# Hybrid attention and Mamba-2 layer: three of four groups of bf16 transposes go from TensorE to transposing DMAs

### What is the reference?

```python
def reference(x, ...):                      # one layer, x (16, 2048, 1024)
    u = rms_norm(h, norm_pre_mix)
    q, k, v, qi, ki, wi, z, xbc, dt = split(u @ w_in)
    ki = layer_norm(ki)
    attn = sparse_attention(q, k, v, qi, ki, wi * IDX_HEADS ** -0.5, rel_bias)
        # score = sum_h w relu(qi . ki), causal; each query keeps its top 256 keys;
        # 8 heads of 64, 2 kv heads, T5 relative bias, softmax
    ssd = ssd_mixer(z, xbc, dt, ...)
        # causal conv of width 4 on x/B/C, SiLU; chunked scan, chunk 128, 8 heads of 64,
        # 2 groups, state 128; y * silu(z); RMS norm per group of 256
    h = h + rms_norm(concat(attn, ssd) @ w_out)
    f = rms_norm(h) @ w_mlp_up              # 1024 -> 4096
    h = h + rms_norm(square(relu(f)) @ w_mlp_down)
    return h
```

### Which lines change?

The input norm's output, the mixer's B and the mixer's normed output are transposed by DMAs that ScalarE issues, SBUF to SBUF, with no PSUM and no copy: two of 128x1024, one of 128x512 and two of 128x512 for a pair. Each issue stands behind a wait for the ScalarE instruction that wrote its source. The input norm's DMA is issued in AN, right after the norm, and stage A loses its first two steps. B's is issued in S between the second and third of the four activations that make B and C. The mixer norm's is issued in X. The second norm keeps its transposes on TensorE. The order of stages in the mix changes, the position of U, D and X around the turn of a sequence too, and one store is issued earlier. Renamed semaphores are left out of the diff.

```diff
--- before.py
+++ after.py
@@ -342,7 +342,7 @@
     c32, x32 = [flat(Hn_sb)[0:24, q * 256:(q + 1) * 256] for q in range(2)]
     t16 = flat(yoff_sb).bitcast(BF16)[0:24, 0:256]
 
-    B_tok = take(BF16, [128, 2, 256])
+    B_tok = take(BF16, [128, 2, 2, 128])
     H_sb = take(F32, [128, 8, 64])
     Hbf = take(BF16, [128, 8, 64])
 
@@ -469,21 +471,21 @@
 
     def s_mix(po, pa, p, pf):
 
-        o, a, t, s = cut("O", po, 5), cut("A", pa, 13), cut("O2", po, 2), cut("S", p, 6)
+        o, a, t, s = cut("O", po, 5), cut("A", pa, 13)[2:], cut("O2", po, 2), cut("S", p, 6)
         go, gf = cut("GO", po, 1), cut("GF", pf, 1)
-        return (s[0:1] + a[0:1] + s[1:3] + a[1:2] + s[3:4] + gf + o[0:4] + a[2:4] + go + a[4:5] + s[4:5]
-                + a[5:10] + s[5:6] + a[10:12] + o[4:5] + a[12:13] + t[0:2])
+        return (s[0:4] + gf + o[0:4] + a[0:1] + go + a[1:3] + s[4:5] + a[3:9] + o[4:5] + a[9:10] + s[5:6]
+                + t[0:1] + a[10:11] + t[1:2])
 
     def s_X(p, lo, hi):
-        return cut("X", p, 20)[lo:hi]
+        return [x for x in cut("X", p, 20)[lo:hi] if x[2] % 10 != 9]
 
     order = []
     for p in range(NP + 2):
         pa = p + 1 if p + 1 < NP and not first(p + 1) else -1
         up, dn = cut("U", p - 2, 16), cut("D", p - 2, 16)
         if first(p) or p >= NP:
-            order += weave(s_AT(p - 1), weave(up, s_X(p - 1, 0, 10)) + weave(dn[0:8], s_X(p - 1, 10, 19))
-                           + cut("AN", p, 2) + dn[8:16])
+            order += weave(up[0:10], s_X(p - 1, 0, 10))
+            order += weave(s_AT(p - 1), up[10:16] + weave(dn[0:8], s_X(p - 1, 10, 19)) + cut("AN", p, 2) + dn[8:16])
             order += s_X(p - 1, 19, 20) + cut("F", p - 2, 1)
             order += s_mix(p - 1, p if p < NP else -1, -1, p - 2)
             order += s_I(p) + cut("T", p, N_TCUT) + cut("AN", pa, 2) + cut("SN", p, 1)
@@ -606,7 +608,7 @@
     def tensor(e):
         pe = Queue(e)
         a_free = [(v_setup, 1)] * 4
-        b_free = [(a_xb, 0)] * 4
+        b_free = [(v_setup, 0)] * 4
         taken = [0]
 
         def weights():
@@ -639,17 +641,9 @@
             return mm
 
         def stage_A(p, k):
-            if k < 2:
-                pe.wait_ge(a_xb, 2 * p + k + 1)
-                pe.wait_ge(*b_free[k])
-                pT = bb(k).bitcast(BF16)
-                for kc in range(8):
-                    mm = e.transpose(out=pT[:, kc * 128:(kc + 1) * 128], in_=xb[:, k, kc * 128:(kc + 1) * 128],
-                                     identity=ident_bf)
-                mm.then_inc(p_xT, 1)
-                b_free[k] = (a_uT, 2 * p + k + 1)
-            elif k < 4:
-                pe.wait_ge(a_uT, 2 * (p + 1))
+            if k < 4:
+                for a in range(2):
+                    pe.wait_ge(d_uT[a], 16 * (p + 1))
                 pe.wait_ge(*b_free[k - 2])
                 pe.wait_ge(a_win, 9)
                 w = weights_in(p, k)
@@ -810,14 +804,6 @@
                                       start=True, stop=True)
                 mm.then_inc(p_GT, 1)
                 a_free[2] = (a_GT, p + 1)
-                pe.wait_ge(*a_free[0])
-                pT = ab(0).bitcast(BF16)
-                for a in range(2):
-                    for g in range(2):
-                        mm = e.transpose(out=pT[:, (2 * a + g) * 128:(2 * a + g + 1) * 128],
-                                         in_=BCT[:, g, a * 128:(a + 1) * 128], identity=ident_bf)
-                mm.then_inc(p_B, 1)
-                a_free[0] = (a_B, p + 1)
 
         def stage_X(p, k):
             a, u, k = k // 10, 2 * p + k // 10, k % 10
@@ -856,28 +842,14 @@
                 mm.then_inc(p_y, 1)
                 b_free[lo] = (a_y, u + 1)
             elif k == 5:
-                pe.wait_ge(a_B, p + 1)
+                pe.wait_ge(d_B, 16 * (p + 1))
                 pe.wait_ge(o_Xd, u + 1)
                 pe.wait_ge(*b_free[hi])
                 for g in range(2):
-                    mm = e.matmul(out=bb(hi)[:, g * 256:(g + 1) * 256], lhsT=B_tok[:, a, g * 128:(g + 1) * 128],
+                    mm = e.matmul(out=bb(hi)[:, g * 256:(g + 1) * 256], lhsT=B_tok[:, g, a, :],
                                   rhs=Xd_sb[:, 4 * g:4 * g + 4, :], start=True, stop=True)
                 mm.then_inc(p_H, 1)
                 b_free[hi] = (a_Hn, u + 1)
-            elif k == 9:
-                pe.wait_ge(a_gn, 2 * (u + 1))
-                if a == 0:
-                    pe.wait_ge(*b_free[lo])
-                    pT = bb(lo).bitcast(BF16)
-                    b_free[lo] = (a_mixS, u + 1)
-                else:
-                    pe.wait_ge(*a_free[1])
-                    pT = ab(1).bitcast(BF16)
-                    a_free[1] = (a_mixS, u + 1)
-                for c4 in range(4):
-                    mm = e.transpose(out=pT[:, c4 * 128:(c4 + 1) * 128], in_=ssd_tok[a][:, c4 * 128:(c4 + 1) * 128],
-                                     identity=ident_bf)
-                mm.then_inc(p_ssdT, 1)
 
         def stage_O(p, k):
             if k == 4:
@@ -885,7 +857,8 @@
             cg, nh = k // 2, k % 2
             w = weights().rearrange("p (a b) -> p a b", a=4)
             pe.wait_ge(o_mixA, 2 * (p + 1))
-            pe.wait_ge(a_mixS, 2 * (p + 1))
+            for a in range(2):
+                pe.wait_ge(d_mixS[a], 16 * (p + 1))
             for a in range(2):
                 if cg == 0:
                     pe.wait_ge(*b_free[2 * a + nh])
@@ -978,7 +951,7 @@
         def stage_AN(p, a):
             u = 2 * p + a
             act.wait_ge(d_x, 16 * max(u + 1, 2))
-            act.wait_ge(p_xT, u - 1)
+            act.wait_ge(d_uT[a], 16 * p)
             src = xt1 if u == 1 else xt
             act.wait_ge(p_hnT, 2 * turned_before(p))
             e.activation(out=xb[:, a, :], in_=src, func=AF.Square, accum_out=ss[:, a:a + 1]).then_inc(a_xnorm, 1)
@@ -989,15 +962,12 @@
             e.activation(out=rstd[:, a:a + 1], in_=sd[:, a:a + 1], func=AF.Exp, scale=-0.5).then_inc(a_xnorm, 1)
             act.wait_ge(a_xnorm, 3 * u + 3)
             e.activation(out=xb[:, a, :], in_=src, func=AF.Copy, scale=rstd[:, a:a + 1]).then_inc(a_xb, 1)
+            act.wait_ge(a_xb, u + 1)
+            act.wait_ge(p_z, 2 * p)
+            e.dma_start_transpose(out=uT[:, :, a * 128:(a + 1) * 128], in_=xb[:, a, :]).then_inc(d_uT[a], 16)
 
         def stage_A(p, k):
-            if k < 2:
-                act.wait_ge(p_xT, 2 * p + k + 1)
-                act.wait_ge(p_z, 2 * p)
-                e.activation(out=uT[:, :, k * 128:(k + 1) * 128],
-                             in_=bb(k).bitcast(BF16).rearrange("p (a b) -> p a b", a=8),
-                             func=AF.Copy).then_inc(a_uT, 1)
-            elif k < 4:
+            if k < 4:
                 c = 2 * (k - 2)
                 act.wait_ge(p_q, 2 * p + k - 1)
                 act.wait_ge(p_qk, AU[2 * (p - 1)] if p >= 2 else 0)
@@ -1110,6 +1080,10 @@
                     act.wait_ge(p_BC, 2 * p + c4 // 2 + 1)
                     e.activation(out=BCT[:, c4, :], in_=ab(2 + c4 // 2)[:, (c4 % 2) * 256:(c4 % 2) * 256 + 256],
                                  func=AF.Silu, bias=pp[:, PP_CONVB + 4 + c4:PP_CONVB + 5 + c4]).then_inc(a_BC, 1)
+                    if c4 == 1:
+                        act.wait_ge(a_BC, 4 * p + 2)
+                        e.dma_start_transpose(out=B_tok.rearrange("p g a c -> p (g a) c"),
+                                              in_=BCT[:, 0:2, :].rearrange("p g t -> p (g t)")).then_inc(d_B, 16)
                 act.wait_ge(a_z, 2 * (p + 1))
                 e.activation(out=flat(sz[p % 2]), in_=flat(sz[p % 2]), func=AF.Silu).then_inc(a_sz, 1)
             elif k == 5:
@@ -1126,8 +1100,6 @@
                 act.wait_ge(p_GT, p + 1)
                 act.wait_ge(o_WT, 4 * p)
                 e.activation(out=flat(GT_sb), in_=ab(2), func=AF.Copy).then_inc(a_GT, 1)
-                act.wait_ge(p_B, p + 1)
-                e.activation(out=flat(B_tok), in_=ab(0).bitcast(BF16)[:, 0:512], func=AF.Copy).then_inc(a_B, 1)
                 act.wait_ge(o_dte, p + 1)
                 e.activation(out=dte, in_=dte, func=AF.Exp).then_inc(a_dte, 1)
 
@@ -1153,7 +1125,7 @@
                 e.activation(out=flat(Hn_sb), in_=bb(hi), func=AF.Copy).then_inc(a_Hn, 1)
             elif k == 8:
                 act.wait_ge(o_y, 2 * (u + 1))
-                act.wait_ge(p_ssdT, u - 1)
+                act.wait_ge(d_mixS[a], 16 * p)
                 for g in range(2):
                     e.activation(out=ssd_tok[a][:, g * 256:(g + 1) * 256], in_=y_sb[:, g * 256:(g + 1) * 256],
                                  func=AF.Square, accum_out=ssg[:, g:g + 1]).then_inc(a_gss, 1)
@@ -1166,15 +1138,12 @@
                 for g in range(2):
                     e.activation(out=ssd_tok[a][:, g * 256:(g + 1) * 256], in_=y_sb[:, g * 256:(g + 1) * 256],
                                  func=AF.Copy, scale=rsg[:, g:g + 1]).then_inc(a_gn, 1)
+                act.wait_ge(a_gn, 2 * (u + 1))
```

(29 more changed lines are left out.)

### What did one profiled run look like?

The page is one execution under the profiler, slowest core; times in us unless marked ns, Lnnn a source line. Parts: engine busy times, 40 slices in busy tenths (PEclk is TensorE's granted clock), DMA queues, the critical chain, the costliest instruction groups (busy, mean ns, idle before and its releaser), DMA issues.

```text
span 2730.0 us, 47909 instructions; the slowest of 8 cores (2710.8 to 2730.0 us)
## 1 busy us (share of the span) xinstructions
PE 2100.6 (77%) x14616; PEld 1270.2 (47%) x14616; DVE 1691.8 (62%) x3541; ACT 1566.9 (57%) x2651; POOL 1173.4 (43%) x1072
## 2 busy tenths in 40 slices
PE   3625668989888878846879798989888888882967
PEld 2404526464555536324356464646463635531535
DVE  2166274867879798992004448494959889798000
ACT  4425437576766657553565556566675756653652
POOL 0173635445463615333235463636352543513533
PEclk9758889989999989977989898989899989995979
DMA  9888976655555637423457565656474644632446
GB/s 278 260 273 257 307 234 220 211 191 192 201 186 194 205 109 230 139 93 116 160 187 230 200 218 195 214 192 215 163 233 140 208 153 159 200 101 77 157 153 223
DMA packets 154108, 523.62 MB, mean 192 GB/s; under 512 B 16513, under 2 KB 32001, under 8 KB 151170
## 3 DMA queue, kind: packets, MB, share of 16 engines
q1 hardware_dynamic: 139154, 452.40, 50.4%
q0 software_dynamic: 13552, 56.63, 6.7%
q10 hardware_dynamic: 1152, 11.53, 1.3%
HBM read 468.92 MB, written 42.99 MB: 188 GB/s over the span
## 4 chain that ended last, share of the span: by engine, by line
PE 50%; issue 16%; ACT 14%; DMA 8%; POOL 6%; DVE 3%; SPq 2%; ACTq 0%; POOLq 0%; DVEq 0%
PE be L915 13%; PE be L928 11%; PE be L637 6%; PE be L893 4%; PE al L765 3%; DMA arena<-w_down 3%; PE al L739 2%; SPq L1696 2%; DMA arena<-x 2%; ACT arena L1083 2%; PE al L744 2%; PE al L789 1%; DMA E_d<-arena 1%; POOL arena L1588 1%; ACT arena L1199 1%
## 5 line engine op out<-in xcount | busy, mean ns | idle before, releaser
L1391 DVE TENSOR_SCALAR_CACHE_REDUCE arena<-arena 128x384 int8<-128x384 f32 (+6 forms) x728 | 1048.0, 1477 | 1.5 <-DVE arena L1400 1.5
L1357 DVE SCALAR_TENSOR_TENSOR arena<-al,arena 128x512 f32<-128x512 f32 (+3 forms) x320 | 213.8, 670 | 591.7 <-ACT al L1073 572.0
L915 PE MATMUL be<-arena 128*128 128x256 bf16 x4096 | 523.3, 288 | 10.5 <-ACT arena L1222 9.0
L928 PE MATMUL be<-arena 128*128 128x512 bf16 x2048 | 498.0, 391 | 7.2 <-DMA arena<-wblk 6.4
L1083 ACT ACTIVATE arena<-al 128x1024 bf16<-128x1024 f32 x272 | 278.0, 1022 | 355.8 <-PE al L744 252.7
L915 PEld LDWEIGHTS be<-arena 128*128 128x128 bf16 x4096 | 411.5, 103 | 105.6 <-issue 34.8
L1622 POOL TENSOR_TENSOR arena<-arena 128x512 bf16<-128x512 f32 x256 | 267.1, 1047 | 350.2 <-ACT arena L1222 348.5
L928 PEld LDWEIGHTS be<-arena 128*128 128x128 bf16 x2048 | 203.9, 101 | 262.5 <-issue 43.6
L637 PE MATMUL be<-arena 128*128 128x256 bf16 x2048 | 249.8, 284 | 65.9 <-ACT be L1187 33.6
L1222 ACT ACTIVATE arena<-be 128x512 f32<-128x512 f32 x256 | 152.5, 596 | 248.7 <-PE be L915 235.2
L637 PEld LDWEIGHTS be<-arena 128*128 128x128 bf16 x2048 | 206.4, 102 | 110.7 <-issue 76.2
(11 more groups left out here) (191 smaller groups left out, 3217.5 us busy)
## 6 DMA issues: line engine op xcount, KB each, us to landing
arena<-wblk SPq DMA_DIRECT2D x730, 512.0 KB, 4.7
arena<-x SPq DMA_DIRECT2D x64, 512.0 KB, 5.9
arena<-w_up POOLq DMA_DIRECT2D x16, 1024.0 KB, 12.7
out<-arena SPq DMA_DIRECT2D x32, 512.0 KB, 6.6
wblk<-arena POOLq DMA_DIRECT2D x29, 512.0 KB, 8.9
arena<-w_in ACTq DMA_DIRECT2D x8, 1408.0 KB, 17.9
arena<-w_down POOLq DMA_DIRECT2D x16, 512.0 KB, 10.8
arena<-w_down POOLq DMA_DIRECT2D x8, 1024.0 KB, 11.7
```

What stands on the lines that cost most here:

```text
L915: mm = e.matmul(out=bb(k % 2)[:, f * 256:(f + 1) * 256], lhsT=wv[:, kc, f * 128:(f + 1) * 128], rhs=hnT[:, kc, :], start=(kc == 0), stop=( ...
L928: mm = e.matmul(out=bb(2 * a + nh), lhsT=aT[:, 4 * fg + f4, a * 128:(a + 1) * 128], rhs=w[:, f4, :], start=(fg == 0 and f4 == 0), stop=(fg ...
L1357: e.scalar_tensor_tensor(out=Sc, in0=ab(2 * (n % 2) + half)[:, 0:wd], scalar=wI[p % 2][:, a, h:h + 1], in1=pert[:, c:c + wd] if h == 0 els ...
L1391: e.tensor_scalar(out=junk8[:, a, 0:n], in0=S2[:, a, 0:n], scalar1=thr[:, a:a + 1], scalar2=None, op0=ALU.is_ge, op1=ALU.add, accum_out=cn ...
```

### What were the times without the change?

| | |
|---|---|
| median of 3 executions | 2725.14 us (2719.17 to 2912.26) |
| profiled execution | 2731.59 us, span of its slowest core 2730.0 us |
| spans of the 8 cores | 2710.8 to 2730.0 us |
| TensorE busy | 2100.6 us (77%) |
| VectorE busy | 1691.8 us (62%) |
| ScalarE busy | 1566.9 us (57%) |
| GpSimd busy | 1173.4 us (43%) |

### What was expected?

TensorE and ScalarE alternate between down and next input projection; elsewhere in the long phases VectorE limits. A 70 us ceiling, cut to 45 us by VectorE's search, less 25 us for issues left about 20 us: 2705 us, range 2640 to 2795.

### What happened to the run time?

New time over old: 1.033, so slower.

The changed kernel takes 1.033 times the time of the kernel before, 95% interval 1.0294 to 1.0365: about 90 us more.

The account below looks back on a forecast made before the run.

Parts of the forecast that it names:

- 45 us given back by the removed transposes: Over 16 pairs: what is left of a 70 us ceiling, as VectorE's search sets the period in about a third.
- 25 us for the issues: Loss over 16 pairs if a third of ScalarE's queue time for 5 transposing DMAs a pair reaches TensorE.
- The price of an issue: On ScalarE's queue: each transposing DMA guessed at 1 to 3 us, with no profile row pricing it.
- The share that reaches TensorE: Where TensorE alternates with ScalarE's exponentials: a third of the issue time assumed to reach TensorE.
- The reordering: Mix: four convolution steps move into the wait for the norm's squares; output projection starts about 4.5 us sooner.
- the traffic would fit: DMA engines: the 0.9 MB a pair should fit, their share being 0.63 in the busiest steady stretch.
- latency would be hidden: Transposing DMAs: started well before their readers, so their latency should be hidden.
- 16 pairs at 4.5 us: Mix of each pair: the output projection's start forecast about 4.5 us sooner.
- 49 us of TensorE work: Transposes of input norm, B and mixer norm leave TensorE: about 49 us, 3 us a pair.
- the ceiling: Most that 16 pairs could gain from removed TensorE work and the earlier output projection: 70 us.
- The rival in the prediction: Issue holds ScalarE 4 us or longer, or small packets delay weight blocks: about 2800 us; slower by over 2%, 0.27.

### Why was the prediction wrong?

The forecast was 2705 us, about 20 us faster, as 45 us given back by the removed transposes less 25 us for the issues. The kernel became 90 us slower.

**The main cause is the issue of the DMAs from ScalarE.** The kernel before with nothing changed but 80 tiny transposing DMAs issued there, whose results nobody reads, took 1.024 of its time: 65 us. The changed kernel with its DMAs issued by SyncE instead took 1.005, not 1.033. Each issue takes 1.1 to 1.2 us of ScalarE's queue whatever it moves, it stands behind the end of the instruction that wrote its source, and the next activation starts 1.4 us late on average. Two of five stand in the input norms amid the attention, where TensorE waits for each exponential: at one of them TensorE's wait went from 0.99 to 2.87 us, and with SyncE issuing it was 0.99 us again.

- *The price of an issue, guessed at 1 to 3 us, was right. The share that reaches TensorE was mis-sized, and the term was set too low even by its own figures.* It said that a third of 80 issues at 1 to 3 us reaches TensorE; that is 27 to 80 us, and the sum took 25. 80 issues of 1.4 us are 112 us of ScalarE, of which a third would be 37; 65 us came through, more than half. ScalarE is busy only 57% of the span, but where it alternates with TensorE its delays are paid nearly in full: the stretch of the down projection has two issues a pair, 2.8 us of ScalarE, and grew by 3.0 us with nothing but the issues added. In the changed kernel it grew by 5.9 us a pair, of which 3.3 us are waits; its granted clock fell from 0.954 to 0.911. At one place matmuls behind the longer wait took 1.04 us in place of 0.61. With the issues alone they kept 0.60 us there and the clock of the stretch fell only to 0.941, and with SyncE issuing it was 0.937, so only a part of the clock's loss goes with the issues; the rest was not isolated.
- *The reordering was counted only as a gain.* The output projection did start sooner, 5.9 us behind the down projection and not 11.6. But the same edit moved the mixer's decay step behind the value projection, and its chain through ScalarE and small GpSimd operations then ended after TensorE had reached the mixer's first matmul: 42.0 us of waits for GpSimd there, against 1.1 us. This one move alone, in the kernel before, cost 1.0116 (32 us); undone in the changed kernel it gave 39 us back. The prediction did not follow this chain.
- *That the traffic would fit was wrong: it was put at nothing.* The DMA share of 0.63 left room on average, but the packets come among the weight blocks. Blocks that overlapped a transpose landed in 7.7 us, the others in 4.8, and TensorE's wait for blocks in the down projection rose from 6.4 to 29.0 us. With an eighth or a quarter of the bytes moved from the third pair on, 36 us came back (32 us with the decay step early).
- *That latency would be hidden held in the steady pairs and failed for the second pair of each sequence*, whose transposes have little ahead of them: TensorE waited 26.6 and 13.0 us there for landings, and the two input projections of a sequence's start lay 17.5 us further apart in all. With SyncE issuing, where the same transposes landed in 3.1 us and not 10.5, the two distances were 50.3 and 45.7 us, no more in sum than before the change (57.0 and 41.1). With the decay step alone put back they were 60.0 and 46.8 us. So the 17.5 us are counted within the costs of issue, order and traffic and not beside them.
- *The 45 us given back by the removed work agree with the sum of the runs, in part by luck.* 65 us of issues, 32 to 39 of order and 32 to 36 of traffic are 129 to 140 us. 90 were measured, so 39 to 50 were given back, with the errors of all four figures on it. With order and traffic undone 65 less 45 would be 20 us; 0.7%, 19 us, was measured. But the working does not add up: 16 pairs at 4.5 us are 72 us without any of the 49 us of TensorE work that was taken away, and the ceiling was put at 70 us for both.

The rival in the prediction, that an issue holds ScalarE 4 us or longer or that small packets hold up the weight blocks, at about 2800 us, named two of the three right mechanisms and nearly the right time, though the range ended at 2795 us and so left its own rival out. Its price for an issue was wrong: it did not need 4 us. Nothing in it stood for the order.

The Trainium skill, "DMA: Bandwidth & Descriptors", section "Issuing engines are not separate DMA queues", says that issuing from several engines saves only sequencer time, "which is usually small relative to the DMA itself". In the traces an issue takes 1.2 us against a median landing of 6.4 us from ScalarE's queue, which agrees, and of 2.8 us from SyncE's, where it is not so small. They show beside it that this small time is dear on a queue whose next instruction TensorE is waiting for: with SyncE as the issuer the kernel took 1.005 of the time before, and with ScalarE 1.033.

### What carries over to other kernels?

Before a DMA is put on a compute engine's queue, look at what stands next in that queue and who waits for it: a delay on an engine that alternates with the busiest one is not hidden by a low busy share (here 65 of 112 us came through at 57% busy, and nearly all of it where the two alternate). Issue it from a queue with nothing urgent in it. When an edit removes work and reorders what is left, follow every chain that the removed work had been covering, and price the new order by itself.

### What did the runs show of the hardware?

- The issue of a transposing DMA hardly depends on its size: by the median 1.10 us of the queue for 128x128, 1.19 for 128x512, 1.23 for 128x1024, on ScalarE, and 1.22 to 1.24 for the last on SyncE.
- The transposes of the changed kernel are 59904 packets for 14.7 MB. That is one for each of its 57344 rows of 256 bytes and 32 more for each of the 80 DMAs; the same count gives the 12800 packets of the 80 DMAs of 128x128. On ScalarE's queue the 256 KB transposes took 10.5 us to land (median), twice the 4.9 us of a 512 KB weight block; issued in the weight blocks' own queue they took 3.1 us. The Trainium skill, "DMA: Bandwidth & Descriptors", section "Queues, rings and completion order", says that SyncE and ScalarE each own a ring on every one of the same 16 DMA engines. That blocks and transposes in flight together land later (blocks in 7.7 us, others in 4.8) agrees with that; how the engines share their time between two rings was not measured.
